# First projections of an encoder layer: the order of evacuation, rope, lambda, value-weight parts and weight parts

### Which function is being tuned?

```python
h = modulate(rms_norm(x, g_pre_mix), sh1, sc1)
z = h @ w_in                        # one combined input projection
qa, ka, va, qi, ki, wi, qb, kb, vb, ga, gb = split(z)
qi, ki = rope(qi, pos), rope(ki, pos)       # indexer queries (8 heads), one indexer key
score = relu(qi . ki) weighted by wi        # picks the top-k keys for sparse attention
lam = exp(sum(lam_q1 * lam_k1)) - exp(sum(lam_q2 * lam_k2)) + lam_init   # differential attention
# then both attentions, gates, output projection, SwiGLU
```

### What does the change do?

The first tile's evacuation and rope come ahead of the lambda exponential on ScalarE, of lambda's two operations on VectorE and of all value-weight parts. Whole parts of the next weights come ahead of value-weight parts and of splits. The split of the indexer key moves behind the second tile's evacuation. The value-weight parts go in groups of three and five, no longer four, two and two. The order of the DMA queue's own list is as before.

```diff
@@ -138,11 +138,13 @@
     s = []
     def project(c, values=()):
 
-        s.extend([("part", AT[c], 0, KC)] * (AT[c] >= N_FIRST) + [("end", AT[c])] + [("vsplit", k) for k in values])
+        s.extend([("part", AT[c], 0, KC)] * (AT[c] >= N_FIRST) + [("end", AT[c])])
         if ROPE_AT[c] < N_VEC:
-            s.extend([("split", AT[c]), ("hi", AT[c])])
-
-    for c, values in zip(ROPES[:N_KI], ((4, 5), (6, 7), (), (), ())):
+            ready = {0: (), 1: (AT[ROPES[0]], AT[ROPES[1]])}.get(ROPE_AT[c], (AT[c],))
+            s.extend([("split", r) for r in ready[:-1]] + [("hi", AT[c])] + [("vsplit", k) for k in values])
+            s.extend([("split", r) for r in ready[-1:]])
+
+    for c, values in zip(ROPES[:N_KI], ((0, 1, 2), (3, 4, 5, 6, 7), (), (), ())):
         project(c, values)
     s += [("vload",)]
     rounds = [(t, r) for t in (4, 3, 2, 0) for r in range(ROUNDS[t])]
@@ -1031,10 +1033,6 @@
                     modulate0(kc)
                 modulated_hi(kc)
             hi(2)
-            act.wait_ge(lam_dots, 1)
-            act.activation(lam[:, 0:2], lam[:, 0:2], ACT.Exp).then_inc(lam_exp, 1)
-            for k in range(4):
-                hi_v(k)
 
             def rope_evac(c):
                 n, r = tile_of[c], ROPE_AT[CH[c]]
@@ -1107,6 +1105,9 @@
                         rope_evac(c)
                     else:
                         gate_evac(*CH[c])
+                    if c == 0:
+                        act.wait_ge(lam_dots, 1)
+                        act.activation(lam[:, 0:2], lam[:, 0:2], ACT.Exp).then_inc(lam_exp, 1)
                 elif s[0] == "hi":
                     hi(s[1] + RING)
                 elif s[0] == "otr" and s[2] in OT_ACT:
@@ -1571,11 +1572,6 @@
                 v.tensor_tensor(wv_l[:, k, :], rawv[:, k % RAW_V, :], wv_h[:, k, :].bitcast(F32), ALU.subtract)\
                  .then_inc(wv_lo, 1)
 
-            v.wait_ge(lam_exp, 1)
-            link(v.tensor_tensor(lam[:, 2:3], lam[:, 0:1], lam[:, 1:2], ALU.subtract))
-            link(v.tensor_scalar(lam[:, 2:3], lam[:, 2:3], -1.0, -LAM_INIT, ALU.mult, ALU.add))
-            for k in range(4):
-                v_lo(k)
             v.wait_ge(trig_in, 32)
 
             def rope(c):
@@ -1644,6 +1640,10 @@
                 if s[0] == "end":
                     if ROPE_AT.get(CH[s[1]], N_VEC) < N_VEC:
                         rope(s[1])
+                    if s[1] == 0:
+                        v.wait_ge(lam_exp, 1)
+                        link(v.tensor_tensor(lam[:, 2:3], lam[:, 0:1], lam[:, 1:2], ALU.subtract))
+                        link(v.tensor_scalar(lam[:, 2:3], lam[:, 2:3], -1.0, -LAM_INIT, ALU.mult, ALU.add))
                 elif s[0] == "vsplit":
                     v_lo(s[1])
                 elif s[0] == "vload":
```

### What does the profiler show before the change?

The page is one execution under the profiler, slowest core; times in us unless marked ns, Lnnn a source line. Parts: engine busy times, 40 slices in busy tenths (PEclk is TensorE's granted clock), DMA queues, the critical chain, the costliest instruction groups (busy, mean ns, idle before and its releaser), DMA issues. The chain is left out here.

```text
span 936.3 us, 17134 instructions
## 1 busy us (share of the span) xinstructions
PE 881.8 (94%) x6488; PEld 853.5 (91%) x6488; DVE 667.3 (71%) x1225; ACT 461.4 (49%) x882; POOL 339.0 (36%) x192
## 2 busy tenths in 40 slices
PE   3988999999998999999899998999999999999995
PEld 1688999999998889999899898999999999999994
DVE  4765878788778676288995899999999999000006
ACT  4665445556567555354435854444445448222221
POOL 2123007446465231135564124333333330554350
PEclk9899999999999999999999999999999999999998
DMA  9854053673575324458675112222222222222202
GB/s 363 329 164 119 1 142 130 172 190 94 151 198 172 106 82 145 152 182 286 238 247 190 65 45 82 101 91 90 91 91 91 91 77 93 94 87 68 94 32 102
DMA packets 41650, 124.93 MB, mean 133 GB/s; under 512 B 5792, under 2 KB 10912, under 8 KB 41184
## 3 DMA queue, kind: packets, MB, share of 16 engines
q1 hardware_dynamic: 36800, 115.59, 37.9%
q10 hardware_dynamic: 4768, 8.24, 2.5%
HBM read 101.43 MB, written 10.33 MB: 119 GB/s over the span
## 5 line engine op out<-in xcount | busy, mean ns | idle before, releaser
L1402 POOL TENSOR_TENSOR wlo<-raw,whi 128x1024 fp32r<-128x1024 f32 x53 | 129.8, 2452 | 257.8 <-ACT whi L965 250.4
L2070 PE MATMUL pj<-hh,whi 128*128 128x288 f32 x544 | 124.7, 311 | 3.8 <-ACT zs L1049 2.4
L2070 PE MATMUL pj<-hh,wlo 128*128 128x288 f32 x544 | 117.5, 298 | 0.0
L2070 PE MATMUL pj<-hl,whi 128*128 128x288 f32 x544 | 116.9, 297 | 0.0
L1455 POOL TENSOR_TENSOR op_lo<-ssum,op_hi 128x512 fp32r<-128x512 f32 x40 | 53.4, 1356 | 150.4 <-PE pj L2317 127.1
L2070 PEld LDWEIGHTS pj<-hh,whi 128*128 128x128 f32 x544 | 87.5, 193 | 6.3 <-issue 3.0
L2018 DVE RECIPROCAL rstd<-rms 128x288 f32<-128x288 f32 x2 | 3.9, 1952 | 122.0 <-ACT rms L1226 122.0
L2070 PEld LDWEIGHTS pj<-hl,whi 128*128 128x128 f32 x544 | 88.2, 190 | 0.0
L2070 PEld LDWEIGHTS pj<-hh,wlo 128*128 128x128 f32 x544 | 88.2, 190 | 0.0
L1290 ACT ACTIVATE op_hi<-ssum 128x512 fp32r<-128x512 f32 x80 | 50.3, 629 | 73.2 <-DVE ssum L1811 55.3
L1464 POOL TENSOR_TENSOR dlo<-rawd,dhi 128x1408 fp32r<-128x1408 f32 x14 | 47.2, 3369 | 83.6 <-ACT dhi L1350 83.6
(11 more groups left out here) (295 smaller groups left out, 2787.4 us busy)
## 6 DMA issues: line engine op xcount, KB each, us to landing
raw<-in_w_s SPq DMA_DIRECT2D x54, 512.0 KB, 4.8
sraw<-in_w_s SPq DMA_DIRECT2D x40, 512.0 KB, 4.3
rawa<-in_w_col SPq DMA_DIRECT2D x32, 512.0 KB, 4.6
rawd<-in_w_d SPq DMA_DIRECT2D x16, 704.0 KB, 4.1
kz<-tw SPq DMA_DIRECT2D x40, 208.0 KB, 4.8
raw<-in_w_ada SPq DMA_DIRECT2D x16, 512.0 KB, 10.3
g_raw<-gz ACTq DMA_DIRECT2D x16, 288.0 KB, 4.3
gate<-g_raw SPq DMA_DIRECT2D x8, 576.0 KB, 5.4
```

What stands on the lines that cost most here:

```text
L1402: pool.tensor_tensor(rest, raw_of(c), whole.bitcast(F32), ALU.subtract).then_inc(w_lo, 1)
L2070: ins = mm(pj[tile % 2][:, h, 0:HALF], w[:, slot(c), b:b + P], x[:, kc, h * HALF:(h + 1) * HALF], start=(kc == first and w is whi and x is ...
```

### How fast was the old version?

| | |
|---|---|
| median of 3 runs | 939.84 us |
| the profiled execution: time, span | 938.08 us, 936.3 us |
| TensorE busy | 881.8 us, 94% of the span |
| VectorE, ScalarE, GpSimd busy | 667.3, 461.4, 339.0 us |
| weight's whole part on ScalarE, 128x1024 | 1.04 us (L965, at 60.54 us) |
| one copy of an evacuation, of three | 0.65 us (L1049, at 54.52 us) |
| a pair of a projection's matmuls, start to start | 0.27 us (at 56.32 and 56.59 us) |
| rope on VectorE (L719, L720, L728) | 0.76, 0.75, 0.76 us (from 48.33 us) |

### What was predicted before the run?

TensorE, 94% busy, was taken as the bound. With the fifth projection 4.6 us later, 1.7 us of likely half clock and up to 1 us back in the indexer, the sum was about +5.5 us: 945.3 us, range 941 to 949.

### What happened to the run time?

Run time went up by 1.1%.

The changed kernel took 949.97 us (median of 4 runs, 949.09 to 953.34) against 939.92 us of the kernel before (median of 4, 939.04 to 943.28): 10.05 us more, a ratio of 1.0107 with a 95% interval of 1.0081 to 1.0132. The profiled execution took 949.09 us, its span 947.3 us, 11.0 us over the span before. TensorE is as busy as it was in microseconds (882.0 against 881.8): it stood still for longer.

What follows compares the result with a forecast made beforehand.

Steps and rivals of the forecast that it cites:

- The evacuation right after the first tile is full removes the 2.40 us wait and the half clock behind it, 4.1 us: Before the third projection: wait and half clock go, third projection starts near 46.0, fourth ends near 59; 4.1 us gained.
- The first value rest ends near 51.4: On VectorE: the rest, now behind rope, lambda and the fourth weights' whole part, ends near 51.4 instead of 45.9.
- The load lands near 58: DMA queue: the fifth projection's raw weights, estimated at 6 to 7.6 us from the first value rest's end, land near 58.
- From there whole part, GpSimd's rest, five value rests, split and evacuation, in series: ScalarE after the load: 1.04, 2.40, 3.8, 1.17 and 1.95 us; fifth projection starts near 68.7 against 64.14, 4.6 us later.
- VectorE is held by GpSimd's rest: Behind a whole part: GpSimd's 2.40 us rest starts at once and holds VectorE operations until it ends.
- Not slower if the weights land by 54 and VectorE is not held, with the fifth projection near 62.4: Case at the fifth projection: under both conditions it starts near 62.4 and the time is about 938 us.
- A half-clock stretch during the fifth projection, 1.7 us: TensorE after the long gap before the fifth projection: another half-clock stretch is likely, 1.7 us.
- In the indexer up to 1 us comes back: Indexer, after the fifth projection: up to 1 us of the loss is regained.
- this slowing for the evacuations: Fifth projection: without half clock, evacuations slowed by GpSimd's rest before each split would hold TensorE about as much as 1.7 us.
- Nothing is absorbed later: Rest of the run: the sum of about +5.5 us is not absorbed, since TensorE stays nearly full.
- The strongest rival: From the experiments: the new order puts GpSimd's rest over each rope on VectorE and slows every tile; no chance given.

### Why was the prediction right in direction and too small?

The main cause of the 10 us: the third tile's evacuation, for which the fifth projection waits, ended at 70.4 us instead of 63.6, and the projection started 6.4 us late. ScalarE runs its list in order. In front of that evacuation stands, before as after, a split that waits for all eight value rests; in front of this split the change put a weights' whole part that waits for a load, and behind that whole part five value parts with their rests. The load itself is issued behind the eighth value load, which waits for the first value rest, and the change made that rest later (51.4 us against 45.9). TensorE waited 11.72 us. Issuing that load earlier, with nothing else changed, brought the wait to 6.36 us and the time from 949.97 to 944.53 us; moving the split behind the evacuation as well brought them to 0.54 us and 939.40 us, against 940.05 us before. In this order, then, about 5.4 us of the loss are the load's, and 5.1 us come of the split in front of the evacuation, each with the half clock and the later waits that hang on it. The split's place was not new: in the kernel before it started at 59.47 us, in the changed kernel at 67.28.

Point by point:

- *The evacuation right after the first tile is full removes the 2.40 us wait and the half clock behind it, 4.1 us.* Right: the third projection started 2.46 us earlier, the fourth ended near 58.9, and the offset there is -4.0 us.
- *The first value rest ends near 51.4.* Right: the load that follows it left at 51.50.
- *The load lands near 58.* This step failed, too early by 2 us. The forecast counted 6 to 7.6 us from the end of the first value rest at 51.4. The row of weight loads that it named, from the kernel before, has a median of 7.6 us, and nothing in it gives the 6. A value load and a cache load went ahead in the queue, so the weight load was issued at 52.58; it took 7.4 us, the lower end of three weight loads in flight together (7.4, 8.0 and 8.8 us), and ScalarE started at 59.98.
- *From there whole part, GpSimd's rest, five value rests, split and evacuation, in series.* Right, and 10.6 us long: 59.98 to 70.58. The forecast's own terms add up to 10.4 us, and from 58 to 68.4, not 68.7. So the fifth projection started at 70.58, not 68.7: the 1.9 us of this are the load's.
- *VectorE is held by GpSimd's rest.* Right. The five value rests took 5.41 us, while in the kernel with the earlier load, without that overlap, they took 3.79. The Trainium skill, "SBUF — State Buffer", section "Who interferes with whom", says that a VectorE instruction with two SBUF inputs contends with a GpSimd instruction that reads SBUF, and that issue order decides who blocks. The trace agrees: with GpSimd's rest first (71.51 to 74.12 us), a rope operation took 2.81 us instead of 0.76 and ended at 74.73. The other direction is less clean: in the kernel with the evacuation moved alone, GpSimd's rest started at 52.86 us, while VectorE's value rests ran to 53.07 and the key rest followed at once to 54.01; it took 3.35 us instead of 2.40.
- *Not slower if the weights land by 54 and VectorE is not held, with the fifth projection near 62.4.* The first condition alone was not enough: with the load put ahead, the whole part started at 52.35, but a rope operation was held (2.85 us instead of 0.76) and the fifth projection started at 64.84.
- *A half-clock stretch during the fifth projection, 1.7 us.* Right: 4.4 us of it, 1.9 us lost.
- *In the indexer up to 1 us comes back.* This step failed, and it is the largest miss in the sum: 4.3 us were lost by the first attention logits where up to 1 was to be gained. Whole parts in front of splits bring GpSimd's rest onto the rope of each tile, so a turn on ScalarE, from one split to the next, went from 6.7 to 7.5 us. The prediction had named this slowing for the evacuations; it did not carry it on. The first indexer logits waited 1.43 us for their operand instead of 0.49, the second wait rose from 2.09 to 2.28 us, and behind it came a further half-clock stretch, 1.4 us, where the kernel before had none. In the tile ahead of the first attention logits the same overlap (GpSimd's rest from 147.56 to 149.99 us) made one rope operation 2.94 us instead of 0.75, and TensorE waited 2.58 us there instead of 0.79. With splits in front of whole parts again from the second query tile on, 0.6 us did come back at the first indexer logits, and the wait at the attention fell to 1.19 us: these two losses are mostly the overlap's. The half clock in the indexer is not shown to be: it came in that kernel too, behind a wait of 2.82 us, and cost 2.5 us. The rows of the rope and the split:

In the changed kernel (VectorE, then ScalarE; the same two rows of the kernel before follow in a second fence):

```profile
147.66 2.94 DVE L722 TENSOR_TENSOR zs<-zs,sin 128x576 f32<-128x576 f32 x1
...
151.43 1.17 ACT L1063 ACTIVATE q<-ro 128x1152 fp32r<-128x1152 f32 x1 [4.00 <-DVE ro L730]
```

```profile
136.80 0.75 DVE L720 TENSOR_TENSOR zs<-zs,sin 128x576 f32<-128x576 f32 x1
...
138.39 1.17 ACT L1065 ACTIVATE q<-ro 128x1152 fp32r<-128x1152 f32 x1 [2.75 <-DVE ro L728]
```

- *Nothing is absorbed later.* Nearly right: 12.6 us at the first attention logits, 11.0 at the end. Half-clock stretches that fall at other places in the two traces nearly cancel (1.5 us near 180 us before, 1.6 near 577 us after); the difference is mostly shorter waits, 0.6 us at 178 and 1.2 between 430 and 449 us of the kernel before.

The sum: 6.4 us at the fifth projection against 4.6 forecast, 1.9 of half clock against 1.7, and 4.3 more by the first attention logits (0.9, then 1.6 of half clock and longer wait in the indexer, then 1.8) against a gain of up to 1; 1.6 of these 12.6 us are no longer seen at the end. The load's 1.9 us alone would have left the time inside the range; with the loss up to the attention it went out. The strongest rival, GpSimd's hold on VectorE in the new order, is a part of these last terms and about 1.6 us of the 10.6 us chain (value rests 5.41 us against 3.79), and not the main cause: with the old order of splits and whole parts from the second query tile on, the kernel still took 949.50 us, and with the load ahead and the split behind the evacuation it took 939.40 with a rope operation still held for 2.86 us. Moving the first evacuation, rope and lambda alone, with the old order behind it, took 941.48 us, so that half of the change does no measurable harm; it also brings nothing, since the fourth projection then waits 3.93 us for its weights' rest.

The half-clock stretches late in the run each begin within about 1 us of the end of a wait of TensorE: 1.79 us at 178.5 in the kernel before, 2.31 us at 313.4 and 2.93 us at 575.8 in the changed one. The same two waits in the kernel before (2.27 us at 302.8, 2.94 us at 566.3) were followed by the full clock. What decides between the two stays open; no run here isolates it.

### What carries over to other kernels?

Before the order on an engine is changed, follow what waits for the operations that come later by it, through the other queues: here the first value rest came 5.5 us later, a value load waited for it, and the weight load behind that one in the DMA queue came as much later, which cost 5.4 us. Work that only a later consumer needs (here a split that waits for eight rests) is a risk in front of a copy that frees a PSUM tile for TensorE: it stood there before with little loss (the fifth projection waited 1.26 us, for GpSimd), and once its rests came late, taking it away was worth 5.1 us. A wait removed early in a chain pays only if the operations one tile on are ready too.

### What was not expected of the hardware?

Waits of a length close to each other had different clocks behind them. After TensorE's waits of 2.40 us (before, at 48.4) and 2.28 us (after, at 101.1) the granted clock was at half, 1.2 GHz, for some 3.4 us, which cost 1.6 and 1.4 us; after that of 2.09 us at 91.6 us in the kernel before it stayed at 2.4 GHz. The length of the wait does not sort them: after 2.58 us at 158.0 us in the changed kernel and 2.94 us at 566.3 us in the kernel before the clock stayed full, and after 1.79 us at 178.5 us in the kernel before it fell. Three weight loads of 512 KB that left the queue within about 1.1 us (52.6 to 53.7), behind a value and a cache load, landed after 7.4 to 8.8 us, where the median of all weight loads of this kind is 4.8 us in the page before.
